# Weights of the first two chunks in pieces of their own, x and tile 0 in one load each, y in two stores

## The diff under test

Before, all 24 chunks lay in one array in HBM, in which a partition's row of a chunk is 16 KB; a load of one tile took 4 KB from each row, a half of tile 0 took 2 KB. Now the four tiles of the first chunk are four blocks, and the halves of the second chunk are two, each block in one piece. x is one load instead of two (5 KB a partition instead of 2.5 KB) and tile 0 is one load; x's load comes first, then tiles 0 to 3. The constants are loaded between the halves of the second chunk instead of after them. The multiplication with ones for the sum of squares follows tile 1 instead of tile 0. y goes out in two stores (slices 0 to 3 by SyncE, 4 to 7 by ScalarE) instead of three (0 to 2, 3 to 5, 6 to 7), and VectorE scales slices 0 to 3 and 4 to 5 instead of 0 to 2 and 3 to 5.

```diff
--- before.py
+++ after.py
@@ -57,7 +57,7 @@
     return buffer[:, at:at + K * n].rearrange("p (k t) -> p k t", k=K)
 
 
-def program(nc, x_t, consts, past, weights, y_t, state_t):
+def program(nc, x_t, consts, past, w_first, w_second, w_rest, y_t, state_t):
     with ExitStack() as ctx:
         def sb(name, *shape):
             return ctx.enter_context(nc.sbuf_tensor(name, [P, *shape], F32))
@@ -91,9 +91,8 @@
         stat = [stat_bank[:, 0:256], stat_bank[:, 256:512]]
         conv_sum = ctx.enter_context(nc.psum_tensor("conv_sum", [P, K * OWN], F32))
 
-        x_in, cst_in, past_in = [sem("x_in0"), sem("x_in1")], sem("cst_in"), sem("past_in")
-        tile0_in = [sem(f"tile0_in{half}") for half in range(2)]
-        first_in, chunk1_in = {q: sem(f"first_in{q}") for q in range(1, PER)}, sem("chunk1_in")
+        x_in, cst_in, past_in = sem("x_in"), sem("cst_in"), sem("past_in")
+        first_in, chunk1_in = [sem(f"first_in{q}") for q in range(PER)], sem("chunk1_in")
         w_loaded = [sem(f"w_loaded{s}") for s in range(SLOTS)]
         pool_const = sem("pool_const")
         xg_ready, x_squared, x_added, x_summed, x_root, x_rinv, z_ready = (
@@ -135,32 +134,27 @@
             return row[:, :].unsqueeze(1).broadcast_to([P, n, row.shape[1]])
 
         KH = K // 2
-        Y_DVE = 6
+        Y_FIRST, Y_DVE = 4, 6
         block = ctx.enter_context(nc.Block())
 
         @block.sync
         def _(sp):
-            for half in range(2):
-                js = slice(KH * half, KH * (half + 1))
-                sp.dma_start(x[:, js, :], x_t[:, js, :]).then_inc(x_in[half], 16)
-                sp.dma_start(ring[:, 0, 0, js, :], weights[0][:, 0, js, :]).then_inc(tile0_in[half], 16)
-            for q in range(1, PER):
-                sp.dma_start(ring[:, 0, q, :, :], weights[0][:, q, :, :]).then_inc(first_in[q], 16)
-            sp.dma_start(ring[:, 1, 0:PER // 2, :, :], weights[1][:, 0:PER // 2, :, :]).then_inc(w_loaded[1], 16)
-            sp.dma_start(ring[:, 1, PER // 2:PER, :, :], weights[1][:, PER // 2:PER, :, :]).then_inc(chunk1_in, 16)
+            sp.dma_start(x[:, :, :], x_t).then_inc(x_in, 16)
+            for q in range(PER):
+                sp.dma_start(ring[:, 0, q, :, :], w_first[q]).then_inc(first_in[q], 16)
+            sp.dma_start(ring[:, 1, 0:PER // 2, :, :], w_second[0]).then_inc(w_loaded[1], 16)
             sp.dma_start(cst[:, :, :], consts).then_inc(cst_in, 16)
+            sp.dma_start(ring[:, 1, PER // 2:PER, :, :], w_second[1]).then_inc(chunk1_in, 16)
             for c in range(2, len(CHUNKS)):
                 if c == 3:
                     sp.dma_start(past_s[:, :], past).then_inc(past_in, 16)
                 if c >= SLOTS:
 
                     sp.wait_ge(tile_done, PER * (c - SLOTS + 1))
-                sp.dma_start(ring[:, c % SLOTS, :, :, :], weights[c]).then_inc(w_loaded[c % SLOTS], 16)
-            for n in range(2):
-                js = slice(Y_DVE // 2 * n, Y_DVE // 2 * (n + 1))
-                sp.wait_ge(y_ready, n + 1)
-                sp.dma_start(y_t[:, js, :], h[:, js, :]).then_inc(y_stored, 16)
-            sp.wait_ge(y_stored, 48)
+                sp.dma_start(ring[:, c % SLOTS, :, :, :], w_rest[c - 2]).then_inc(w_loaded[c % SLOTS], 16)
+            sp.wait_ge(y_ready, 1)
+            sp.dma_start(y_t[:, 0:Y_FIRST, :], h[:, 0:Y_FIRST, :]).then_inc(y_stored, 16)
+            sp.wait_ge(y_stored, 32)
             sp.wait_ge(state_stored, 16)
 
         @block.gpsimd
@@ -197,7 +191,7 @@
             act.wait_ge(pool_const, 1)
             A.activation(table[:, :], eps[:, 0:1], ACT.Sqrt).then_inc(table_step, 1)
             for h_ in range(2):
-                act.wait_ge(x_in[h_], 16)
+                act.wait_ge(x_in, 16)
                 A.activation(sq[:, KH * h_:KH * (h_ + 1), :], x[:, KH * h_:KH * (h_ + 1), 0:TZ], ACT.Square).then_inc(x_squared, 1)
             act.wait_ge(x_summed, 1)
             A.activation(root[:, :], stat[0][:, 0:TZ], ACT.Sqrt, bias=eps[:, 0:1]).then_inc(x_root, 1)
@@ -247,8 +241,9 @@
                 A.activation(sq[:, j, 0:TS], h[:, j, :], ACT.Square).then_inc(h_squared, 1)
             act.wait_ge(h_summed, 1)
             A.activation(root_h[:, :], stat[0][:, 0:TS], ACT.Sqrt, bias=eps[:, 0:1]).then_inc(h_root, 1)
+            act.wait_ge(y_ready, 2)
             act.wait_ge(y_last_ready, 1)
-            A.dma_start(y_t[:, Y_DVE:K, :], h[:, Y_DVE:K, :]).then_inc(y_stored, 16)
+            A.dma_start(y_t[:, Y_FIRST:K, :], h[:, Y_FIRST:K, :]).then_inc(y_stored, 16)
 
         @block.vector
         def _(dve):
@@ -256,7 +251,7 @@
 
             for h_ in range(2):
                 js = slice(KH * h_, KH * (h_ + 1))
-                dve.wait_ge(x_in[h_], 16)
+                dve.wait_ge(x_in, 16)
                 V.tensor_tensor(xg[:, js, :], x[:, js, 0:TZ], x[:, js, TZ:TX].broadcast_to([P, KH, TZ]), ALU.mult)\
                     .then_inc(xg_ready, 1)
             dve.wait_ge(x_squared, 2)
@@ -399,10 +394,9 @@
             dve.wait_ge(h_root, 1)
             V.reciprocal(rinv_h[:, :], root_h[:, :]).then_inc(h_rinv, 1)
             dve.wait_ge(h_rinv, 1)
-            for n in range(2):
-                js = slice(Y_DVE // 2 * n, Y_DVE // 2 * (n + 1))
+            for js in (slice(0, Y_FIRST), slice(Y_FIRST, Y_DVE)):
                 dve.wait_ge(hg_ready, js.stop)
-                V.tensor_tensor(h[:, js, :], hg[:, js, :], per_token(rinv_h, Y_DVE // 2), ALU.mult).then_inc(y_ready, 1)
+                V.tensor_tensor(h[:, js, :], hg[:, js, :], per_token(rinv_h, js.stop - js.start), ALU.mult).then_inc(y_ready, 1)
 
         @block.tensor
         def _(pe):
@@ -415,7 +409,7 @@
             def tile(t):
                 kind, j = TILES[t]
                 c, q = divmod(t, PER)
-                if c == 0 and q:
+                if c == 0:
                     pe.wait_ge(first_in[q], 16)
                 elif c and q == 0:
                     wait_loaded(pe, c)
@@ -425,8 +419,6 @@
                     wait_emptied(pe, t - BANKS)
                 src = {"out": merged, "pb": yb, "pa": ya}.get(kind, z if c else xg)
                 for k in range(K):
-                    if t == 0 and k % KH == 0:
-                        pe.wait_ge(tile0_in[k // KH], 16)
                     if t in (0, PER) and k % KH == 0:
                         pe.wait_ge(z_ready if t else xg_ready, k // KH + 1)
                     if (kind, j) == ("pb", 0):
@@ -440,7 +432,7 @@
                 last.then_inc(tile_done, 1)
 
             for t, (kind, j) in enumerate(TILES):
-                if t == 1:
+                if t == 2:
                     pe.wait_ge(pool_const, 2)
                     pe.wait_ge(x_added, 1)
                     channel_mean(stat[0], x_sum[:, :]).then_inc(x_summed, 1)
@@ -457,7 +449,7 @@
             channel_mean(stat[0], sq[:, K - 1, 0:TS], start=False).then_inc(h_summed, 1)
 
 
-_NAMES = ("x_t", "consts", "past", "weights")
+_NAMES = ("x_t", "consts", "past", "w_first", "w_second", "w_rest")
 _OUTS = {"y_t": (P, K, TS), "state_t": (P, 2 * K * (HALO + HALO_B))}
 
 
@@ -489,14 +481,17 @@
         w = w_of[kind][:, CW * half:CW * (half + 1)]
         return w.reshape(K, P, PER, P).transpose(1, 2, 0, 3)
 
-    weights = np.stack([chunk(kind, half) for kind, half in CHUNKS])
+
+    weights = {"w_first": np.ascontiguousarray(chunk(*CHUNKS[0]).transpose(1, 0, 2, 3)),
+               "w_second": np.ascontiguousarray(chunk(*CHUNKS[1]).reshape(P, 2, PER // 2, K, P).transpose(1, 0, 2, 3, 4)),
+               "w_rest": np.stack([chunk(kind, half) for kind, half in CHUNKS[2:]])}
     in_maps = []
     for c in range(CORES):
         past = np.concatenate([channels_first(np.asarray(state_conv_a)[0, c]).reshape(P, -1),
                                channels_first(np.asarray(state_conv_b)[0, c]).reshape(P, -1)], axis=1)
         in_maps.append({
             "x_t": channels_first(np.concatenate([tokens[OWN * c:OWN * c + HALO + OWN], x_sample[c:c + 1], np.asarray(norm_g)])),
-            "consts": consts, "past": past, "weights": weights})
+            "consts": consts, "past": past, **weights})
 
     nc = bacc.Bacc("TRN2", target_bir_lowering=False, num_devices=1)
     args = [nc.dram_tensor(n, in_maps[0][n].shape, F32, kind="ExternalInput").ap() for n in _NAMES]
```

## The computation

```python
def mixer_layer(h, ...):
    z = rmsnorm(h, norm_g)
    proj = einsum('btd,de->bte', z, w_in)      # 1024 x 9216
    a_val, a_glu, a_gate, b_h, b_c, b_b, b_gate, m_a, m_b = split(proj)
    u_a = a_val * sigmoid(a_glu)
    c_a = layernorm(causal_dwconv(buf_a, u_a, conv_a_w) + conv_a_b, ln_a_g, ln_a_b)   # width 31
    y_a = silu(c_a) * silu(a_gate)
    y_b = b_b * causal_dwconv(buf_b, b_c * b_h, conv_b_w) * silu(b_gate)              # width 3
    merged = sigmoid(m_a) * (y_a @ w_pa) + sigmoid(m_b) * (y_b @ w_pb)
    return h + merged @ w_out
y = rmsnorm(h, final_norm_g)                   # and the tails of the two convolutions' inputs
```

## The kernel as it stood

| | before |
|---|---|
| time, median of 3 runs | 200.34 us (200.05 to 201.03) |
| profiled execution: its time / span of the slowest core | 200.8 us / 199.0 us |
| spans of the 8 cores | 196.2 to 199.0 us |
| TensorE busy in the span | 183.1 us (92%) |
| VectorE / ScalarE / GpSimd busy | 106.7 / 34.6 / 10.7 us |
| DMA, first four of 40 slices (4.98 us each) | 123, 226, 311, 331 GB/s |
| DMA, mean of the span | 263 GB/s, 52.30 MB |
| granted TensorE clock, all slices but the last | 9 (90% or more of full speed) |

### Its profile

How to read it: one execution, slowest core, us unless ns; L and a number is a source line. 1 busy time by engine, 2 the same in 40 slices (tenths; PEclk the granted TensorE clock), 3 DMA queues, 4 the chain that set the end, 5 groups by cost and what they waited for, 6 DMA issues and landing times.

```text
span 199.0 us, 3707 instructions; the slowest of 8 cores (196.2 to 199.0 us)
## 1 busy us (share of the span) xinstructions
PE 183.1 (92%) x1546; PEld 182.4 (92%) x1546; DVE 106.7 (54%) x356; ACT 34.6 (17%) x86; POOL 10.7 (5%) x30
## 2 busy tenths in 40 slices
PE   0589999999999999999999999999999999999940
PEld 0489999999999999999999999999999999999930
DVE  1345189578979999999689801642110002321141
ACT  4122001101100311101301110434352140001110
POOL 0000000000000000301100000000000000003430
PEclk9999999999999999999999999999999999999997
DMA  5999999999999999999999999999999950000003
GB/s 123 226 311 331 338 336 316 328 316 339 339 329 323 323 319 324 349 336 310 333 296 324 361 326 333 323 336 336 339 326 319 336 194 3 0 0 3 0 0 106
DMA packets 5344, 52.30 MB, mean 263 GB/s; under 512 B 592, under 2 KB 1232, under 8 KB 2256
## 3 DMA queue, kind: packets, MB, share of 16 engines
q1 hardware_dynamic: 5040, 51.67, 80.2%
q10 hardware_dynamic: 288, 0.39, 0.5%
HBM read 51.27 MB, written 0.79 MB: 262 GB/s over the span
## 4 chain that ended last, share of the span: by engine, by line
PE 91%; DMA 4%; DVE 1%; SPq 1%; DVEq 0%; ACT 0%; issue 0%
PE bank L438 90%; DMA ring<-weights 4%; PE stat L413 1%; DVE rinv_h L400 0%; DVEq L61 0%; SPq L145 0%; DVE h L405 0%; SPq L146 0%; ACT root_h L249 0%; ACT sq L247 0%; DVE h L347 0%
## 5 line engine op out<-in xcount | busy, mean ns | idle before, releaser
L438 PE MATMUL bank<-z,ring 128*128 128x129 f32 (+2 forms) x1088 | 126.5, 279 | 0.0
L438 PEld LDWEIGHTS bank<-z,ring 128*128 128x128 f32 x1088 | 126.4, 191 | 0.0
L292 DVE SCALAR_TENSOR_TENSOR conv_sum<-ua,cst,conv_sum 128x128 f32<-128x128 f32 x232 | 62.0, 347 | 0.0
L438 PE MATMUL bank<-xg,ring 128*128 128x159 f32 x64 | 12.5, 364 | 8.1 <-DMA ring<-weights 8.1
L438 PEld LDWEIGHTS bank<-xg,ring 128*128 128x128 f32 x64 | 11.8, 242 | 8.5 <-DMA ring<-weights 8.5
L438 PE MATMUL bank<-gate_b,ring 128*128 128x129 f32 x128 | 14.8, 274 | 0.0
L343 DVE TENSOR_TENSOR mix_a<-bank,mix_a 128x129 f32<-128x129 f32 x8 | 2.3, 292 | 22.9 <-PE bank L438 22.9
L438 PEld LDWEIGHTS bank<-gate_b,ring 128*128 128x128 f32 x128 | 14.6, 191 | 0.0
L438 PE MATMUL bank<-conv_a,ring 128*128 128x129 f32 x128 | 14.5, 274 | 0.0
L438 PE MATMUL bank<-merged,ring 128*128 128x129 f32 x128 | 14.5, 274 | 0.0
L438 PEld LDWEIGHTS bank<-conv_a,ring 128*128 128x128 f32 x128 | 14.4, 191 | 0.0
(11 more groups left out here) (70 smaller groups left out, 73.9 us busy)
## 6 DMA issues: line engine op xcount, KB each, us to landing
ring<-weights SPq DMA_DIRECT2D x22, 2048.0 KB, 23.8
ring<-weights SPq DMA_DIRECT2D x2, 1024.0 KB, 15.2
ring<-weights SPq DMA_DIRECT2D x3, 512.0 KB, 11.0
x<-x_t SPq DMA_DIRECT2D x2, 320.0 KB, 4.8
ring<-weights SPq DMA_DIRECT2D x2, 256.0 KB, 7.0
y_t<-h SPq DMA_DIRECT2D x2, 193.5 KB, 3.3
state_t<-state ACTq DMA_DIRECT2D x1, 256.0 KB, 12.1
cst<-consts SPq DMA_DIRECT2D x1, 152.0 KB, 15.6
```

The source lines that it names most:

```text
L292: V.scalar_tensor_tensor(out=out, in0=u, scalar=const(j, C_WA + i), in1=acc, op0=ALU.mult, op1=ALU.add).then_inc(conv_step, 1)
L438: last = T.matmul(psum(t), ring[:, c % SLOTS, q, k, :], src[:, k, src.shape[2] - width(t):], start=(k == 0), stop=(k == K - 1))
```

## Forecast, written ahead of the run

The prediction took TensorE to bound the kernel: an earlier stream, two tiles and sum by 15.7 us against 16.1, gains 0.9 us with a somewhat quicker load, and the tail next to nothing; 199.5 us, range 198.3 to 200.9.

## On the chip

New time over old: 0.9938, so faster.

The changed kernel takes 199.05 us (median of 16 runs, 198.23 to 199.79) against 200.22 us of the kernel before beside it; the ratio is 0.9938, 95% interval 0.9923 to 0.9954, so it is 0.62% faster. Timed a second time, on another chip, beside two kernels that hold one half of the change each, it was 0.9953 (0.9929 to 0.9978). In some executions, whatever the kernel, the cores of one die or of both take some 25 us longer at a granted clock near 0.86; these are left out, and where no run was free of them only the undisturbed cores are compared.

A forecast was written before the change was run, and what follows sets the result against it.

The forecast's parts named there:

- TensorE binds, and the change acts only through the start of its stream and the tail: Whole kernel: TensorE's tiles run without a wait from 13.59 us, so only the stream's start and the tail can change.
- All of tile 0 comes near 8.4 us, and two tiles and the sum are done by 15.7: Start: x lands near 5.5 us, tile 0 near 8.4; its matmuls, tile 1 and the sum end at 15.7, against 16.1.
- the 158 read from 48 records: Start of TensorE's stream: 48 matmuls after tile 0 take 7.57 us, 158 ns each, against 311 ns for the first ones.
- the 0.9 us of the forecast: Start: with a load somewhat quicker still than estimated, TensorE's stream gains 0.9 us.
- Longer rows and pieces that lie together speed the load: Loads of x and tile 0: rows of 4 and 5 KB in adjoining pieces raise 126 KB per us to an estimated 175.
- The last piece of y is scaled at 194.66 us as before, so two stores gain next to nothing: Tail: y's last scaled piece still ends at 194.66 us, so two stores instead of three gain next to nothing.
- The way to the other side, tile 0 landing at 9.6 to 10 us: Start: load stays at 126 KB per us, 16 matmuls at 311 ns, ending 1.3 us later, 201.6 us; slower given 0.14.

## Review

### Why the prediction was right in the time and wrong about the end

The main cause of the gain, as far as the runs can rank two causes of like size, is the store of y in two pieces instead of three, which was expected to bring next to nothing: alone it made the kernel before 0.54% faster (0.37 to 0.70) on one chip and 0.36% (0.14 to 0.59) on another. The second cause is that the weights' pieces lie together in HBM. A fit of all measured ratios gives the two stores 0.39% and the pieces 0.29%, with next to nothing for the whole loads, and it misses single ratios by up to 0.27%. By the mean span of all cores, instead of the time of the slowest, the front of the change (all of it but the two stores) gained as much as the stores or more: 1.04 against 0.77 us on one chip, 0.45 against 0.42 on another.

The time, 199.5 us forecast and 199.05 measured, came out well within its range, partly by luck: the forecast put its whole 0.8 us at the front, where the fit gives about 0.45 us to the front and 0.8 to the stores.

- **TensorE binds, and the change acts only through the start of its stream and the tail.** Right. In both traces the stream runs without a wait from about 16 us to the last tile on the slowest core, and the difference lies ahead of it (TensorE ends 1.09 us sooner, mean of 8 cores) and behind it (0.68 us).
- **All of tile 0 comes near 8.4 us, and two tiles and the sum are done by 15.7.** Right in kind and nearly in size: x lands at 5.79 us where 5.5 was forecast, tile 0 starts at 7.91 us, and the sum is done at 15.14 us (means of 8 cores). The full pace of a record is 139 to 141 ns, not the 158 read from 48 records of which some still ran at half pace. Two load issues fell away ahead of tile 0, not three; the third that fell away is a store. And 15.7 us against 16.1 before is a gain of 0.4 us; the 0.9 us of the forecast were taken from a load that is somewhat quicker still, which no row gave.
- **Longer rows and pieces that lie together speed the load.** Both did, but only the pieces showed in the time. With the weights back in one array and all else as changed, tile 0 started at 8.77 us instead of 7.87 on the same chip, and the kernel was only 0.21% faster than before (up to 0.43, or not at all). With x and tile 0 back in halves and the pieces kept, the second half of tile 0 started at 8.96 us, so the whole loads had all of tile 0 in sooner; yet this kernel kept all of the gain (0.62%). TensorE started 2.25 us sooner in it and ended at the same 189.1 us: early matmuls run at about half pace, a gap follows, and the half pace lasts beyond it (18 of the first 32 records at half pace, against 17 without the gap). In the rows the granted clock of these stretches reads 1.00, the level of 2.4 GHz, so the half pace is seen in the records' own times and not in that row. The Trainium skill, "TensorE: Matmul & The Clock Gate" (Part 1: The HAM clock gate), says that the slow clock is the default state and that activity releases it; the records agree in pace, 264 against 137 ns from start to start, but the clock row here does not show it, so that the clock is the reason is not shown.
- **The last piece of y is scaled at 194.66 us as before, so two stores gain next to nothing.** This step failed. Its premise was right: in both kernels the last store is issued 1.53 us after the reciprocal's end (193.15 to 194.68 before, 192.54 to 194.07 after). It stopped at the issue. The kernel ends when the store has landed, and that took 3.56 us before and 2.88 after (means of the last store on 8 cores). In ten traces it goes with how many stores there are and with whether the neighbouring core stores at the same time: 3.8 to 4.2 us with three stores and a neighbour within 0.3 us, 2.1 to 2.2 with two stores and a neighbour over 1.1 us away. At equal distance of the neighbour, two stores land 0.4 to 0.7 us sooner than three. The Trainium skill, "HBM Reference" (Specifications), says that pairs of cores share a domain of HBM and its bandwidth; the landings go by pairs here, cores 0 and 1, 2 and 3 and so on, and by no other pairing. "DMA: Bandwidth & Descriptors" (Anatomy of one DMA) in the Trainium skill says, of the path by GpSimd, that most of a transfer's fixed time is the receipt of the write, heaviest with HBM. The traces agree where the neighbour stored at the same time, with 1.5 us from the last packet's end to the landing (two stores); where it was over 1.1 us away they do not, with 0.4 us of the 2.1.
- **The way to the other side, tile 0 landing at 9.6 to 10 us.** With the one array kept, two of eight cores did about that (9.57 and 10.26 us); the kernel, with two stores, was still not slower than before. But it was 0.62 us slower than the kernel before with two stores on the same chip, so without the pieces and at an equal end the new loads cost about half of the 1.3 us that this way had forecast.
- **What stays open.** Two stores instead of three also mean that the last store has rows of 2,064 instead of 1,548 bytes and goes out alone by ScalarE's queue, where it was the second on SyncE's; these were not tried apart. That the neighbour's store is what delays the landing is read from the sorted traces and was not tested by moving it. The front alone gave 0.49% on one chip and 0.04% (no difference that can be told) on another. The kernel before itself took longer on the first of these, by 0.8 us of mean span.

### What to carry to other kernels

A kernel ends with the landing of its last store, so a tail is costed from the last issue to the landing, with its row in the trace, and not from the last arithmetic. Where a load at the start binds, first look at how its rows lie in memory: here that counted in the time, and one load instead of two halves did not. An average over cores from one profile is one draw: from TensorE's last tile to the end it was 8.1 us in the first trace and 7.3 to 7.6 in three others with three stores (6.8 to 7.4 in six with two).

### What the hardware showed unexpectedly

- Where two neighbouring cores store at the same time, the completion comes later, and not the bytes: with two stores these took 1.7 us in either case, and the landing came 0.4 us after the last of them with the neighbour over 1.1 us away, and 1.5 us after it with the neighbour within 0.3 us (means of 16 and 8 cores).
- A first matmul 2.2 us sooner gave nothing: with a gap behind half a tile, TensorE's last tile ended at 189.14 us instead of 188.86 on the same chip.
- Rows of 4 KB landed sooner from blocks without gaps than 16 KB apart: tile 0 began at 7.87 instead of 8.77 us, with the latest core at 9.09 instead of 10.26.
